# A two-layer decoder trunk on eight cores: another planned order of the first stage, an earlier second input tile, and square before scale

## The chip, the cores and the metric

The kernel runs on the 8 cores of one Trainium2 chip. Each core takes one of eight prompt sequences (2048 tokens, 16 meta tokens put in front) and 16 of 128 sample sequences (4 tokens each), with the same weights. Nothing passes between cores. The metric is the device time of the slowest core in microseconds (us), the median of several runs. TensorE is called PE, VectorE DVE, ScalarE ACT, GpSimd POOL, SyncE SP.

## The reference

```python
def run_trunk(x, rg_conv_in, rg_h_in, sc_in):
    for i in range(DEPTH):                       # 2 layers, d_model 1024
        hn = _rmsnorm(x, norm_mix_pre[i])
        if i % N_MIXERS == 0:                    # layer 0: RG-LRU
            m, cb, hT = _rglru_block(hn, ...)
        else:                                    # layer 1: short gated convolution
            m, cb = _shortconv_block(hn, ...)
        x = x + _rmsnorm(m, norm_mix_post[i])
        f = _swiglu(_rmsnorm(x, norm_ffn_pre[i]), ffn_w_gate[i], ffn_w_up[i], ffn_w_down[i])
        x = x + _rmsnorm(f, norm_ffn_post[i])

def _rglru_block(...):
    gate, xr = split(x @ w_in)                   # 1024 -> 2 x 1024
    xc = causal_conv_width_4(xr) + conv_b
    r, ig = sigmoid(xc @ ga + ga_b), sigmoid(xc @ gx + gx_b)      # four 256 x 256 blocks
    a = exp(-8 * r * softplus(-lam)); u = sqrt(1 - a*a) * ig * xc
    h_t = a_t * h_{t-1} + u_t
    y = (h * gelu(gate)) @ w_out

def _swiglu(x, wg, wu, wd):                      # 1024 -> 2816 -> 1024
    return (silu(x @ wg) * (x @ wu)) @ wd
```

## The kernel before

**Tiles.** A core's 2128 tokens are cut into 6 tiles of 354 or 355, two to a group, three groups. Channels lie on the partitions. One matmul takes a 128x128 block of weights and a tile's 355 columns into one PSUM bank.

**Weights.** They come from memory in slots of 128x2048 through POOL's queue into a ring of 14 slots, `WR`, cast from 32 to 16 bits on the way (0.52 MB written each), 300 fetches in all. A fetch into a used slot waits until PE has done the last matmul that reads it. The fetches go in the order in which `fetch_all` lists them: for group 0 ten slots of the RG-LRU's input and gate weights (`R_FIRST`, slots 0 to 9), four of its output projection (`W_RGO`, slots 10 to 13), then weights of the first FFN.

**Group 0's first stage, here called the ramp.** For each tile: `pre_norm` (ACT squares X into SQ, PE sums with a matrix of ones, ACT makes `RSTD` by Ln and Exp, DVE writes the normed `HNT`), four blocks of `rg_block` and `mixer_out`. The eight blocks are numbered here: unit 0 to 3 of tile 0, unit 4 to 7 of tile 1. One unit has, on PE, 16 matmuls for the convolution's input, 16 for the gelu branch and 8 for the gates; on DVE eight operations of the convolution on PSUM (`AR<-PS,PST`), a product with the input gate, a product with v (v is the square root, made by ACT with Square, Ln and Exp), two scans and the product `G`; on ACT gelu, a copy to 16 bits, four tanh, two exp, and Square, Ln, Exp. Functions of ACT stand in different tables, and a change of table is an instruction of its own.

**Fillers.** After tile 0's mixer and norm, `JF` = 8 FFN units of tile 0 (16 matmuls each, own copies of their weights, lowest rank) may fill PE while tile 1 is still in its units. The next fetches are the full set, slot by slot.

**The order of the work.** `build` lists all operations in program order; class `Plan` (lines 230 to 389) goes through them with its own costs and due times and fixes, before anything runs, each engine's order, the order in which PSUM banks and weight slots are given out, and so which wait stands where. On the chip an engine goes through its own queue in that order. Ties and near ties are shifted by a random offset out of `SEEDS`, one seed a stage. `PN1` is the block of tile 0 after which tile 1's norm is listed, `JA` how many filler weights are fetched before the second copy of the output projection, `X_GATE` the place in `R_FIRST` of the weight whose landing lets SP issue the load of tile 1's X, `TABLE_HOLD` how long the planner puts a change of ACT's table off, `SKEW` by how many units tile 1 follows tile 0 in the short convolution.

**Output projections.** `out_proj` (line 670) is used 24 times: eight banks, each read twice by ACT (scaled into `Y`, squared into `SQ`), DVE folds the squares, PE sums them with ones, ACT makes `RSTD`, DVE scales and adds to X.

Of the kernel before, what the change touches and what calls it, by code (L numbers as in the profile page):

```python
# [7 lines left out]
AF = mybir.ActivationFunctionType  # L8
# [31 lines left out]
W_FF0 = 14  # L40
# [4 lines left out]
W_DN1 = 85  # L45
W_ALL = 96
JF = 8
JA = 4
X_GATE = 5
O_GATE = 1  # L50
W_GATED = 1
SKEW = 7
PRE_FOLD = 0
PRE_HALF = 0
STRONG = 0
XCB_URGENT = 1
CONV_URGENT = 1
GP_U = 0
GP_G = 0
# [1 line left out]
GP_S = 0  # L61
GG0 = (0, 4, 44, 54, 22, 44, 54, 22)
RB0 = (10, 64, 76, 32, 64, 76, 32, 64)
PN1 = 1
PRE_TO = 4
BIAS_R = -100000
CELL = 178
# [99 lines left out]

SEM = {"pe": 0.32, "act": 0.18, "dve": 0.18, "pool": 0.2, "sp": 0.2}
DMA_RATE = {"pool": 190e3, "sp": 230e3}
DMA_BOTH = 60e3  # L170
DMA_LAT = 2.0
TABLE_US = 1.28
TABLE_HOLD = 4
SEEDS = (5674, 0, 66879, 58223, 55177, 31453, 73573, 91806, 63942, 23177, 18211, 40162, 75721, 54175, 84685, 95062)
SPREAD = 12
F_SILU, F_GELU, F_TANH, F_EXP, F_LN = {18}, {11}, {0, 11, 18}, {0, 6}, {6}

# [52 lines left out]
class Plan:  # L230
# [60 lines left out]
    def run(self):  # L291
        for n in self.nodes:
            n.left = len(n.preds)
            for p in n.preds:
                p.succs.append(n)
        cand = {e: [] for e in ENGS}
        for n in self.nodes:
            if n.left == 0:
                cand[n.eng].append(n)
        clock = {e: 0.0 for e in ENGS}  # L300
        dma_free = {"pool": 0.0, "sp": 0.0}
        fams = None
        order = []
        while len(order) < len(self.nodes):
            best = None
            for e in ENGS:
                found = []
                for n in cand[e]:
                    s = max(clock[e], n.ready)
                    taken = []  # L310
                    for b in n.bufs:
                        if b.i is None:
                            got = b.pool.find(b, [i for q, i, _ in taken if q is b.pool], sum(1 for _, _, z in taken if z is b.line))
                            if got is None:
                                s = None
                                break
                            s = max(s, got[0])
                            taken.append((b.pool, got[1], b.line))
                    if s is not None:
                        found.append((s, n))  # L320
                if not found:
                    continue
                first = min(s for s, _ in found)
                if best is not None and best[0] <= first:
                    continue

                def rank(x):
                    s, n = x
                    load = n.fam is not None and fams is not None and not (n.fam & fams)
                    if load and s - n.ready > TABLE_HOLD:  # L330
                        load = False
                    return (-n.strong, load, not n.urgent, all(b.pool.name != "PS" for b in n.bufs), n.prio)
                s, n = min((x for x in found if x[0] <= first + 0.1), key=rank)
                best = (first, s, n)
            assert best is not None, [(e, len(cand[e]), [(c.idx, c.parts[0][2]) for c in cand[e][:4]]) for e in ENGS]
            _, s, n = best
            e = n.eng
            us = n.us
            if n.fam is not None:
                if fams is None or not (n.fam & fams):  # L340
                    us += TABLE_US
                    fams = set(n.fam)
                else:
                    fams = fams & n.fam
            for b in n.bufs:
                if b.i is None:
                    t, i = b.pool.find(b)
                    b.i = i
                    if b.line is not None:
                        b.line.next += 1  # L350
                    for j in range(b.n):
                        b.pool.free[i + j] = None
            clock[e] = s + us
            end = s + us + SEM[e]
            if n.nbytes:
                at = max(s + us, dma_free[e])
                rate = DMA_RATE[e]
                if e == "sp" and dma_free["pool"] > at:
                    rate = DMA_BOTH
                    dma_free["pool"] += n.nbytes / DMA_RATE["pool"]  # L360
                dma_free[e] = at + n.nbytes / rate
                end = dma_free[e] + DMA_LAT
            for b in n.bufs:
                b.left -= 1
                b.end = max(b.end, end)
                if b.left == 0:
                    for j in range(b.n):
                        b.pool.free[b.i + j] = b.end
            n.start, n.end = s, end
            order.append(n)  # L370
            cand[e].remove(n)
            for m in n.succs:
                m.left -= 1
                lag = end if m.eng != e or n.nbytes else clock[e]
                m.ready = max(m.ready, lag - m.lead.get(n.idx, 0.0))
                if m.left == 0:
                    cand[m.eng].append(m)
        return order
# [24 lines left out]
def build(TP):  # L403
# [15 lines left out]
    with ExitStack() as es:  # L419
# [7 lines left out]
        SQ = sb("SQ", [128, 4, 4, W + W % 2], BF16)  # L427
# [104 lines left out]
        def bank(b, n, j=0, lo=0):  # L532
            return lambda: PS[:, b.i + j, lo:n]
# [35 lines left out]
        def fetch_all():  # L569
            fetch(0, R_FIRST, (0, XK(0)[W_GATED:W_GATED + 1]))  # L570
            load_x(0, 1, [slots[(0, R_FIRST[X_GATE])][0]()])
            fetch(0, range(W_RGO, W_FF0), (0, XK(1)) if O_GATE else None)
            fetch(0, range(W_FF0, W_FF0 + JA))
            fetch(0, range(W_RGO, W_FF0))
            fetch(0, range(W_FF0 + JA, W_FF0 + JF))
            for g in range(NGRP):
                fetch(g, range(W_FF0, W_FF1))
                for j in range(FC):
                    if g + 1 < NGRP and j in R_AT:
                        fetch(g + 1, R_AT[j])  # L580
                    fetch(g, [W_FF1 + j])
                fetch(g, range(W_DN1, W_ALL))
                if g + 1 < NGRP:
                    fetch(g + 1, range(W_RGO, W_FF0))
# [9 lines left out]
        def pcol(c, r):  # L594
            return PST[:, c, r:r + 1]
# [74 lines left out]
        def out_proj(g, n, srck, nk, lhs, rhs_of, post_row, yq=None, early=False, last=False):  # L670

            sz = TILES[g * NTILE + n][1]
# [3 lines left out]
            for m in range(KC):  # L676
                b, h = buf("PS", 1, 4), m // 4
                pairs = []
                for k in range(nk):
                    wv, key = lhs(k, m)  # L680
                    pairs.append((wv, rhs_of(k), [key, srck(k)]))
                MM([(bank(b, sz), b(), sz, pairs)], touch=[yq, sq])
                ACTF(lambda h=h, m=m: Y[:, yq.i + h, m % 4, 0:sz], bank(b, sz), AF.Identity, sz, [b()] + PK, [yq(h)], ptr=1, scale=pcol(m, post_row))
                ACTF(lambda h=h, m=m: SQ[:, sq.i + h, m % 4, 0:sz], bank(b, sz), AF.Square, sz, [b()], [sq(m // 2 / 2)])
                if m == 3:
                    fold(sq, 0, 2, 2, sz)
                elif m == 5:
# [359 lines left out]
```

How the kernel before makes its waits and increments, by code:

```python
    def emit(self, name, eng, esem, dsems):  # L143
        def sem_of(k):
            return dsems[k[1]] if isinstance(k, tuple) else esem[k]
        for waits, fn, upd, is_dma in self.q[name]:
            sems = [(sem_of(k), v) for k, v in waits]
            if fn is None:
                for s, v in sems:
                    eng.wait_ge(s, v)
                continue
            attach = None
            if sems and not is_dma:
                attach = sems[0]
                sems = sems[1:]
            for s, v in sems:
                eng.wait_ge(s, v)
            ins = fn(eng)
            if attach is not None:
                ins._wait_ge(attach[0], attach[1])
            if upd is not None:
                if is_dma:
                    ins.then_inc(dsems[upd[1]], 16)
                else:
                    ins.then_inc(esem[upd], 1)
```

## Time and profile before

| | before |
|---|---|
| runs | 1540.64 us, the median of 3 (1539.75 to 1541.24) |
| profiled execution | 1541.4 us; its slowest core, core 6, spans 1539.5 us |
| spans of the other cores | 1532.5 to 1538.1 us |
| busy, core 6 | PE 1472.9, DVE 759.5, ACT 765.3, POOL 158.8 us |
| mean granted TensorE clock, core 6 | 0.980 |
| longest waits of PE | 23.0 us for weights (7 times), 19.6 us for ACT's SQ (10 times), 6.6 us for HNT |

The profile follows core 6. The columns of each kind of row are told with its first group below. An entry in square brackets is the idle time of the engine just before the row and what ended it.

### The profile page before, as it was taken

How to read it: one execution, taken by the hardware profiler on the slowest of the kernel's cores; microseconds unless marked ns; L12 is line 12 of the kernel's file. 1: busy time of each engine (PE TensorE's matmuls, PEld its weight loads, DVE VectorE, ACT ScalarE, POOL GpSimd, SP SyncE). 2: the span in 40 equal slices, each digit the busy share in tenths (PEclk: the TensorE clock that was granted, in tenths of full speed). 3: DMA queues.
4: the chain of work that ended last, by engine and by line, in shares of the span. 5: the costliest groups of instructions: out<-in, count | busy, mean ns of one | idle time of the engine just before them, and what ended most of it. 6: DMA issues, size and time to landing. Idle time of an engine off the chain costs nothing.

```text
span 1539.5 us, 23721 instructions; the slowest of 8 cores (1532.5 to 1539.5 us)
## 1 busy us (share of the span) xinstructions
PE 1472.9 (96%) x9480; PEld 927.7 (60%) x9480; DVE 759.5 (49%) x1322; ACT 765.3 (50%) x1275; POOL 158.8 (10%) x304
## 2 busy tenths in 40 slices
PE   5688999999999999999999999999999999999996
PEld 2344566666566666666666666666666666666664
DVE  4686321376577622732147677872452226664213
ACT  4787312435679844621243579884551133453122
POOL 1011010101011101011010101110101100111100
PEclk9698999999999999999999999999999999999998
DMA  9588795537886566959382869654959726485901
GB/s 173 110 136 140 118 168 94 87 65 134 162 131 125 95 127 122 198 86 165 52 139 54 154 131 148 120 101 93 182 124 157 138 46 113 83 147 82 169 12 76
DMA packets 48206, 182.98 MB, mean 119 GB/s; under 512 B 5344, under 2 KB 5344, under 8 KB 47584
## 3 DMA queue, kind: packets, MB, share of 16 engines
q0 software_dynamic: 43200, 157.31, 61.7%
q1 hardware_dynamic: 4896, 24.16, 4.7%
q8 instruction: 75, 1.23, 0.3%
q14 instruction: 35, 0.29, 0.1%
HBM read 329.58 MB, written 9.14 MB: 220 GB/s over the span
## 4 chain that ended last, share of the span: by engine, by line
PE 87%; DVE 5%; DMA 5%; ACT 2%; issue 1%; POOL 0%; SPq 0%; DVEq 0%; POOLq 0%; ACTq 0%
PE PS L527 87%; DMA WR<-wts 4%; DVE AR L483 2%; DVE HNT L483 1%; DVE Y L483 1%; ACT SQ L483 1%; DVE X L483 1%; ACT AR L483 1%; ACT L483 0%; DMA X<-xin 0%; ACT RSTD L483 0%; DVE G L483 0%; POOL WR L488 0%; ACT Y L483 0%; ACT SIL L483 0%
## 5 line engine op out<-in xcount | busy, mean ns | idle before, releaser
L527 PE MATMUL PS<-HNT,WR 128*128 128x355 bf16 (+4 forms) x6144 | 968.9, 318 | 31.2 <-DMA WR<-wts 23.0
L527 PEld LDWEIGHTS PS<-HNT,WR 128*128 128x128 bf16 x6144 | 604.4, 99 | 384.7 <-DMA WR<-wts 25.9
L527 PE MATMUL PS<-AR,WR 128*128 128x355 bf16 (+1 forms) x2304 | 360.1, 314 | 2.3 <-ACT AR L483 2.3
L527 PEld LDWEIGHTS PS<-AR,WR 128*128 128x128 bf16 x2304 | 222.7, 97 | 131.2 <-ACT AR L483 5.7
L488 POOL DMA_DIRECT2D WR<-wts x300 | 158.6, 531 | 1300.2 <-PE PS L527 1257.7
L483 DVE TENSOR_TENSOR AR<-SIL,PS 128x355 bf16<-128x355 f32 (+1 forms) x264 | 135.4, 523 | 309.7 <-PE PS L527 286.2
L483 ACT ACTIVATE SIL<-PS 128x355 f32<-128x355 f32 (+1 forms) x264 | 120.4, 466 | 317.8 <-PE PS L527 309.3
L483 ACT ACTIVATE Y<-PS,PST 128x355 f32<-128x355 f32 (+1 forms) x192 | 106.7, 556 | 253.4 <-PE PS L527 253.4
L483 ACT ACT_TABLE_LOAD x118 | 151.4, 1283 | 3.1 <-PEq L409 1.1
L483 DVE TENSOR_TENSOR Y<-Y,RSTD 128x1420 f32<-128x1420 f32 (+2 forms) x50 | 78.5, 1574 | 101.2 <-ACT RSTD L483 101.1
L483 DVE TENSOR_TENSOR SQ<-SQ 128x710 bf16<-128x710 bf16 (+3 forms) x72 | 33.8, 469 | 182.2 <-ACT SQ L483 181.3
L527 PE MATMUL PS<-G,WR 128*128 128x355 bf16 (+1 forms) x768 | 121.4, 317 | 2.0 <-DVE G L483 2.0
L527 PEld LDWEIGHTS PS<-G,WR 128*128 128x128 bf16 x768 | 75.4, 98 | 45.1 <-DVE G L483 2.4
L483 DVE SCALAR_TENSOR_TENSOR HNT<-X,PST,RSTD 128x355 bf16<-128x355 f32 (+1 forms) x160 | 81.7, 584 | 30.1 <-ACT RSTD L483 30.0
L483 ACT ACTIVATE SQ<-PS 128x355 bf16<-128x355 f32 (+1 forms) x192 | 88.3, 460 | 0.0
L483 DVE SCALAR_TENSOR_TENSOR AR<-PS,PST,AR 128x355 f32<-128x355 f32 (+2 forms) x144 | 82.8, 575 | 4.9
L483 ACT ACTIVATE AR<-AR 128x710 f32<-128x710 f32 (+3 forms) x96 | 75.4, 793 | 13.5 <-DVE AR L483 11.6
L483 ACT ACTIVATE SQ<-X 128x1420 bf16<-128x1420 f32 (+2 forms) x42 | 55.7, 1333 | 47.6 <-DVE X L483 42.1
L483 DVE SCALAR_TENSOR_TENSOR AR<-AR,PST 128x355 f32<-128x355 f32 (+3 forms) x112 | 59.7, 534 | 26.3 <-ACT AR L483 24.3
L527 PE MATMUL PS<-SQ,ONES 128*128 128x355 bf16 (+1 forms) x264 | 52.2, 330 | 19.7 <-ACT SQ L483 19.6
L483 DVE TENSOR_TENSOR X<-X,Y 128x1420 f32<-128x1420 f32 (+2 forms) x42 | 65.7, 1565 | 1.4
L483 ACT ACTIVATE AR<-PS,HGB 128x355 f32<-128x355 f32 (+1 forms) x96 | 47.3, 556 | 13.8 <-PE PS L527 13.5
(46 smaller groups left out, 433.3 us busy)
## 6 DMA issues: line engine op xcount, KB each, us to landing
WR<-wts POOLq DMA_DIRECT2D x300, 512.0 KB, 9.3
yout<-X SPq DMA_DIRECT2D x10, 710.0 KB, 10.3
Y<-xin SPq DMA_DIRECT2D x8, 710.0 KB, 10.3
HNT<-xin SPq DMA_DIRECT2D x4, 1420.0 KB, 12.7
X<-xin SPq DMA_DIRECT2D x4, 355.0 KB, 6.0
X<-xin SPq DMA_DIRECT2D x2, 710.0 KB, 12.7
yout<-X SPq DMA_DIRECT2D x4, 355.0 KB, 2.3
PST<-pst SPq DMA_DIRECT2D x1, 460.0 KB, 8.2
```

The source lines that it names most:

```text
L483: return getattr(e, method)(*[now(a) for a in args], **{k: now(v) for k, v in kw.items()})
L488: return e.dma_start(out=now(out), in_=now(in_))
L527: return e.matmul(out(), now(lhsT), now(rhs), start=a, stop=z)
```

## The change

The first stage gets another planned order. The planner's rate for POOL's transfers before 65 us is 170e3 bytes a us instead of 190e3 (`DMA_FIRST`); its hold on ACT's table changes is 5 instead of 4 us before 130 us of its own time; tile 1's X is issued when the first weight has landed instead of the sixth (`X_GATE`); tile 1's norm is listed after block 0 instead of block 1 (`PN1`); two instead of four filler weights are fetched ahead of the second copy of the output projection (`JA`); the 16-bit copy in a unit has no special rank; all seeds but one are new. In every `out_proj` each bank is squared first and scaled second. `SKEW` goes from 7 to 8, which lists the same units in the same order (the eighth unit of tile 0 stands before the first of tile 1 either way).

```diff
-JA = 4
-X_GATE = 5
+JA = 2
+X_GATE = 0
...
-SKEW = 7
+SKEW = 8
...
-XCB_URGENT = 1
+XCB_URGENT = 0
...
-PN1 = 1
+PN1 = 0
...
+DMA_FIRST = 170e3
...
-SEEDS = (5674, 0, 66879, 58223, 55177, 31453, 73573, 91806, 63942, 23177, 18211, 40162, 75721, 54175, 84685, 95062)
+HOLD_RAMP = 5
+RAMP = 130.0
+SEEDS = (97594, 40420, 94052, 50292, 89923, 41042, 73422, 32762, 96954, 95560, 8152, 90123, 29593, 54175, 9253, 71989)
...
-                    if load and s - n.ready > TABLE_HOLD:
+                    if load and s - n.ready > (TABLE_HOLD if s > RAMP else HOLD_RAMP):
...
                 rate = DMA_RATE[e]
+                if e == "pool" and at < RAMP / 2:
+                    rate = DMA_FIRST
...
-            fetch(0, range(W_FF0, W_FF0 + JA))
+            fetch(0, range(W_FF0, W_FF0 + min(JA, JF)))
             fetch(0, range(W_RGO, W_FF0))
-            fetch(0, range(W_FF0 + JA, W_FF0 + JF))
+            fetch(0, range(W_FF0 + min(JA, JF), W_FF0 + JF))
...
+                ACTF(lambda h=h, m=m: SQ[:, sq.i + h, m % 4, 0:sz], bank(b, sz), AF.Square, sz, [b()], [sq(m // 2 / 2)])
                 ACTF(lambda h=h, m=m: Y[:, yq.i + h, m % 4, 0:sz], bank(b, sz), AF.Identity, sz, [b()] + PK, [yq(h)], ptr=1, scale=pcol(m, post_row))
-                ACTF(lambda h=h, m=m: SQ[:, sq.i + h, m % 4, 0:sz], bank(b, sz), AF.Square, sz, [b()], [sq(m // 2 / 2)])
```

**Place 1: DVE in the ramp, from unit 3's convolution to tile 1's norm.** Before. `AR<-PS,PST` is unit 3's convolution, the scans are `AR<-AR,HST` (a scan is printed as SCALAR_TENSOR_TENSOR here), `HNT<-X` is tile 1's norm:

```order
L483 TENSOR_SCALAR AR<-PS,PST 128x355
L483 SCALAR_TENSOR_TENSOR AR<-PS,PST,AR 128x355 x3
L483 SCALAR_TENSOR_TENSOR AR<-AR,HST 128x355 x2
L483 COPY HST<-AR 128x2
L483 TENSOR_TENSOR G<-AR 128x710
L483 TENSOR_TENSOR AR<-AR 128x2x355
L483 SCALAR_TENSOR_TENSOR AR<-AR,HST 128x355 x2
L483 COPY HST<-AR 128x2
L483 TENSOR_TENSOR G<-AR 128x710
L483 SCALAR_TENSOR_TENSOR AR<-AR 128x2x355 x2
L483 SCALAR_TENSOR_TENSOR HNT<-X,PST,RSTD 128x355 x8
```

The same place of the changed kernel, beginning with unit 0's product with v:

```order
L488 TENSOR_TENSOR AR<-AR 128x2x355
L488 SCALAR_TENSOR_TENSOR AR<-AR,HST 128x355 x2
L488 COPY HST<-AR 128x2
L488 TENSOR_TENSOR G<-AR 128x710
L488 SCALAR_TENSOR_TENSOR AR<-AR 128x2x355
L488 TENSOR_SCALAR AR<-PS,PST 128x355
L488 SCALAR_TENSOR_TENSOR AR<-PS,PST,AR 128x355 x3
L488 TENSOR_SCALAR AR<-PS,PST 128x355
L488 SCALAR_TENSOR_TENSOR AR<-PS,PST,AR 128x355 x3
L488 SCALAR_TENSOR_TENSOR HNT<-X,PST,RSTD 128x355 x8
L488 COPY HSAV<-HNT 128x24
```

Unit 0's scans and product stand ahead of unit 3's convolution instead of behind it, and tile 1's norm directly behind that convolution. Unit 1's scans and product and two products with the input gate have moved from ahead of the norm to behind it.

**Place 2: the end of the ramp, PE.** Before. `PS<-HNT` x64 are four fillers, `PS<-G` x64 is tile 1's `mixer_out`:

```order
L527 MATMUL PS<-AR,WR 128x355 x8
L527 MATMUL PS<-SQ,ONES 128x355 x8
L527 MATMUL PS<-HNT,WR 128x355 x64
L527 MATMUL PS<-G,WR 128x355 x64
L527 MATMUL PS<-HNT,WR 128x355 x16
L527 MATMUL PS<-SQ,ONES 128x355 x3
L527 MATMUL PS<-HNT,WR 128x355 x80
```

The changed kernel there:

```order
L532 MATMUL PS<-HNT,WR 128x355 x16
L532 MATMUL PS<-AR,WR 128x355 x4
L532 MATMUL PS<-HNT,WR 128x355 x48
L532 MATMUL PS<-G,WR 128x355 x64
L532 MATMUL PS<-HNT,WR 128x355 x16
L532 MATMUL PS<-SQ,ONES 128x355 x3
L532 MATMUL PS<-HNT,WR 128x355 x80
```

Three fillers stand ahead of tile 1's `mixer_out` instead of four. In POOL's queue the fetches that begin with the slot of the last filler before that `mixer_out` (changed kernel) or of the first (before) are these; d1 and so on name the ring's slots. Before:

```order
L488 DMA WR<-wts 128x2048 [waits d1,s_pe]
L488 DMA WR<-wts 128x2048 [waits d3,s_pe]
L488 DMA WR<-wts 128x2048 [waits d0,s_pe]
L488 DMA WR<-wts 128x2048 [waits d5,s_pe]
L488 DMA WR<-wts 128x2048 [waits d10,s_pe]
L488 DMA WR<-wts 128x2048 [waits d11,s_pe]
L488 DMA WR<-wts 128x2048 [waits d12,s_pe]
```

The changed kernel:

```order
L493 DMA WR<-wts 128x2048 [waits d1,s_pe]
L493 DMA WR<-wts 128x2048 [waits d3,s_pe]
L493 DMA WR<-wts 128x2048 [waits d5,s_pe]
L493 DMA WR<-wts 128x2048 [waits d2,s_pe]
L493 DMA WR<-wts 128x2048 [waits d10,s_pe]
```

The last row of each is the fetch of the weight of FFN unit 8, which both tiles use. Before it is the seventh from the first filler's slot on; in the changed kernel it is the fifth from the third filler's.

**Place 3: PE at the end of group 0's last FFN and of group 1's.** `PS<-AR` is the down projection, `PS<-SQ,ONES` the sums of squares, `PS<-G` the next group's `mixer_out`. Before:

```order
L527 MATMUL PS<-SQ,ONES 128x355 x11
L527 MATMUL PS<-G,WR 128x355 x64
```

The changed kernel:

```order
L532 MATMUL PS<-SQ,ONES 128x355 x3
L532 MATMUL PS<-G,WR 128x355 x16
L532 MATMUL PS<-SQ,ONES 128x355 x8
L532 MATMUL PS<-G,WR 128x355 x48
```

The eight sums of the pre-norm now stand behind the first 16 matmuls of the mixer, and the three of the down projection stand first.

## Rows read from the trace of the kernel before

**Rows 1.** Stretches: start:end, length, each engine's busy us (count), granted clock, DMA share, GB/s.

```profile
core 6: us, PE busy (x) PEld busy (x) DVE busy (x) ACT busy (x) POOL busy (x), PEclk, DMA share, GB/s
20.00:30.00 10.00, 7.00 (x36) 3.85 (x35) 7.00 (x12) 3.24 (x6) 0.00 (x0) 0.86 1.05 167
35.00:45.00 10.00, 3.40 (x23) 1.94 (x20) 6.44 (x10) 9.26 (x14) 0.00 (x0) 0.80 1.02 231
0.00:60.00 60.00, 35.45 (x168) 17.92 (x168) 29.88 (x60) 31.57 (x46) 7.75 (x18) 0.89 0.91 166
100.00:130.00 30.00, 22.17 (x108) 10.37 (x106) 26.44 (x37) 27.42 (x41) 3.70 (x7) 0.77 0.93 149
160.00:610.00 450.00, 446.57 (x2913) 284.92 (x2912) 215.68 (x358) 236.50 (x386) 47.02 (x89) 1.00 0.67 118
```

**Rows 2.** Timeline of PE in the ramp: start, us, what, count [idle before].

```profile
26.08 1.50 PE L527 MATMUL PS<-HNT,WR 128*128 128x358 bf16 x8 [3.00 <-DMA WR<-wts]
...
45.52 6.56 PE L527 MATMUL PS<-HNT,WR 128*128 128x355 bf16 x24 [7.12 <-DMA WR<-wts]
...
123.69 13.50 PE L527 MATMUL PS<-HNT,WR 128*128 128x355 bf16 x64 [3.12 <-DVE HNT L483]
137.02 9.97 PE L527 MATMUL PS<-G,WR 128*128 128x355 bf16 x64
...
157.68 11.23 PE L527 MATMUL PS<-HNT,WR 128*128 128x355 bf16 x64 [5.35 <-DMA WR<-wts]
```

**Rows 3.** Timeline of SP and of POOL: loads of tile 1's X, weight fetches.

```profile
32.15 0.83 SPq L488 DMA_DIRECT2D X<-xin  x2
...
48.15 2.12 POOL L488 DMA_DIRECT2D WR<-wts  x4 [35.00 <-DMA X<-xin]
...
130.86 0.54 POOL L488 DMA_DIRECT2D WR<-wts  x1 [15.36 <-PE PS L527]
...
145.09 0.53 POOL L488 DMA_DIRECT2D WR<-wts  x1 [1.93 <-PE PS L527]
```

**Rows 4.** Timeline of DVE in the ramp.

```profile
27.62 0.65 DVE L483 TENSOR_SCALAR AR<-PS,PST 128x355 f32<-128x355 f32 x1 [2.22 <-PE PS L527]
...
36.00 0.65 DVE L483 TENSOR_SCALAR AR<-PS,PST 128x355 f32<-128x355 f32 x1 [1.05 <-PE PS L527]
...
43.78 0.90 DVE L483 TENSOR_TENSOR AR<-AR 128x710 f32<-128x710 f32 x1 [2.02 <-ACT AR L483]
52.11 0.65 DVE L483 TENSOR_SCALAR AR<-PS,PST 128x355 f32<-128x355 f32 x1 [7.43 <-PE PS L527]
...
59.70 0.89 DVE L483 TENSOR_TENSOR AR<-AR 128x710 f32<-128x710 f32 x1
...
63.35 1.70 DVE L483 SCALAR_TENSOR_TENSOR AR<-AR 128x710 f32<-128x710 f32 x2
67.22 4.09 DVE L483 SCALAR_TENSOR_TENSOR HNT<-X,PST,RSTD 128x355 bf16<-128x355 f32 x8 [2.17 <-ACT RSTD L483]
...
135.45 0.89 DVE L483 TENSOR_TENSOR G<-AR 128x710 bf16<-128x710 f32 x1
```

**Rows 5.** Timeline of ACT: the table change before the first filler's silu.

```profile
129.62 1.28 ACT L483 ACT_TABLE_LOAD   x1
```

**Rows 6.** Timeline of ACT and of PE where groups meet.

```profile
620.33 0.56 ACT L483 ACTIVATE Y<-PS,PST 128x355 f32<-128x355 f32 x1 [0.92 <-PE PS L527]
620.78 0.46 ACT L483 ACTIVATE SQ<-PS 128x355 bf16<-128x355 f32 x1
...
622.68 1.24 PE L527 MATMUL PS<-SQ,ONES 128*128 128x355 bf16 x7 [1.79 <-ACT SQ L483]
...
1107.74 1.23 PE L527 MATMUL PS<-SQ,ONES 128*128 128x354 bf16 x7 [1.77 <-ACT SQ L483]
```

**Rows 7.** Timeline of ACT and of PE at the end of the kernel.

```profile
1527.07 0.46 ACT L483 ACTIVATE SQ<-PS 128x354 bf16<-128x354 f32 x1
...
1527.58 0.47 PE L527 MATMUL PS<-SQ,ONES 128*128 128x354 bf16 x2 [0.85 <-ACT SQ L483]
```

## The prediction, made before the changed kernel had run

> **What bounds the kernel now.** First the page: PE is busy for 1472.9 of 1539.5 us of the slowest core, DVE and ACT for half of it, so the kernel is PE's work plus PE's holes. Then PE's busy time by stretch shows where the holes are [rows 1]: in 0 to 60 us PE has worked 35.45 us, in 100 to 130 us 22.17 us, both at a lowered clock (0.89, 0.77), while in 160 to 610 us it is busy for 446.57 us at 1.00. There a matmul takes 446.57 / 2913 = 0.153 us. Up to 157.68 us PE has issued 574 matmuls (the numbered order), which at 0.153 us are 88 us: the ramp loses 70 us, all the rest of the kernel under 10. Third the waits inside the ramp. PE stands 3.00 us for the third weight block, 7.12 us for the ninth, and 5.35 us at the end for the weight of FFN unit 8 [rows 2]. DVE is the engine that hands work on in between: it is idle for 2.22, 1.05, 2.02, 7.43 and 2.17 us between 25 and 67 us, then nearly full until the last `G` at 136.3 us [rows 4], 0.7 us ahead of tile 1's `mixer_out` (137.02 us). Last the two places where groups meet, 1.79 and 1.77 us each [rows 6], and the end, 0.85 us [rows 7].
>
> **Part 1, tile 1's X earlier.** SP issues it at 32.15 us, and POOL's next fetches, which wait for it, go out at 48.15 us [rows 3]. The changed kernel issues it when the first weight is there, about 15.8 us. The ten weights still have the same queue; what X takes from it I read at the ninth weight. PE begins with it at 45.52 us; the sixth had landed by 32.1 us (X hangs on it, 32.15). Three weights in 13.4 us; alone a weight takes 0.524 MB / 167 GB/s = 3.1 us [rows 1], three 9.4 us. So X costs the queue about 4 us. Now the first weights pay it, those behind it not: the third lands at 26.1 + up to 4 = 30, the sixth at 36, the ninth at 45.5 as before (X is ahead of it either way), the tenth near 48.
>
> The row of 35 to 45 us, in which both queues run, shows 231 GB/s against 167 for POOL's alone. The Trainium skill (DMA: Bandwidth & Descriptors, Rules for kernel authors) says that spreading transfers over issuing engines doesn't help bandwidth. By it X's 1.45 MB would cost 1.45 / 167 = 8.7 us and the third weight would land at 35; the sum would be up to 5 us worse. The measurement decides against it here, since the two kinds of transfer together moved more.
>
> **Part 2, DVE's order up to tile 1's norm (place 1).** I walk DVE. Unit 1's convolution starts at 27.62 + 4 = 31.6, unit 2's at 36.00 + 4 = 40.0 and ends after 4.9 us (eight operations) at 44.9. Unit 0's product with v no longer waits for ACT: its exp, Ln chain now stands ahead of the next gelu instead of behind it. Product, two scans, `G` and the product with the gate follow at once: 0.8 + 1.8 + 0.1 + 0.8 + 0.9 = 4.4, up to 49.3. Unit 3's convolution needs 24 matmuls after the ninth weight. Before they took 45.52 to 52.11 at a fallen clock after 7.12 us of standing; now PE has work up to about 42 us, and they take between 24 x 0.153 = 3.7 (49.2) and 6.6 (52.1). I take 50.0, since the pause is half as long. The convolution ends at 54.9, tile 1's norm runs 55.0 to 59.1. Before it ended at 71.3, but DVE had done more by then: the pieces from 59.70 to 65.05 us (a product, two scans, `G`, two products with the gate), 5.35 us. Like for like it is 64.4 against 71.3: **6.9 us gained**. It comes from the hole of 7.43 us, now filled with unit 0's tail, and from the wait for `RSTD`. Bounds: with the convolution at 52.1 it is 4.8; with DVE's idle 3.6 us between 100 and 130 us (30 less 26.44 busy) [rows 1] gone as well it is 10.5.
>
> Between there and the last `G` the same work stands on DVE in both orders, so `G` comes at 136.3 - 6.9 = 129.4 us. ACT has to keep up: between 100 and 130 us it was busy for 27.42 of 30 us [rows 1], and I count one table change more (16 instead of 15 up to the fillers' silu) at 1.28 us [rows 5]. I take that as hidden; if not, it is rival B.
>
> The Trainium skill (ScalarE: Activation LUTs, What ACT_TABLE_LOAD costs) gives a drain of 1.38 us on top of the load, 2.66 us a switch. In the trace the load's 1.28 us are all: the operation behind starts 0.02 us after it. By the page the additional change would cost 2.7 us instead of 1.3.
>
> **Part 3, the end of the ramp (place 2).** PE's last filler before `mixer_out` and the last `G` set its start: 129.6 us instead of 137.02, but with 48 instead of 64 matmuls of fillers done, 16 x 0.153 = 2.4 us of work left for later. What PE waits for next is the weight of FFN unit 8. Before, it was the seventh transfer from the one issued at 130.86 us, and it was there at 157.6: 26.8 us = 7 x 3.1 + 4.9 (issue, first bytes, landing) [rows 2, 3]. Now it is the fifth from the slot of the third filler, free at 129.6: 129.6 + 0.4 + 4.9 + 5 x 3.1 = 150.4. PE itself reaches that point at 129.6 + (574 - 459) x 0.153 = 147.2, so it stands 3.2 us instead of 5.35. At that point 574 matmuls are done in both kernels: 157.7 - 150.4 = **7.3 us gained**. The next weight is one transfer later, 153.5, against 16 matmuls or 2.4 us (152.8): 0.7 us back. After that both tiles use each weight (4.9 us against 3.1), and the queue gets ahead. The ramp: **6.6 us**. The bounds of part 2 give 4.5 and 10.2.
>
> **Part 4, square before scale, and place 3.** ACT reads each bank in `Y` 0.56 and `SQ` 0.46 with starts 0.45 us apart. Of 24 projections PE waits openly for the last square in three. At the end of the kernel the square now starts 0.45 us earlier, and the scale is done before `RSTD` is: **0.45 us**. Where groups meet, the wait came from sums that needed ACT's square of half of X, issued behind Y and SQ; those eight sums now stand behind 16 matmuls (2.4 us). In front are three sums that need the last square: ready at 620.33 + 0.46 = 620.8 where PE is done at 620.1, 0.6 us of standing instead of 1.79. **1.2 us, twice: 2.4 us.** Elsewhere the swap moves nothing that PE waits for: a bank is free when both reads are done. Lower bound 0: the three sums wait for DVE's fold too. The other new seeds shift operations of DVE and ACT at places where PE has work; nothing there is priced, with 1 us either way for the range.
>
> **The sum.** 6.6 + 0.45 + 2.4 = 9.5 us off the profiled 1541.4 us (span 1539.5 and 1.9 around it): 1531.9. The profiled run was 0.8 us above the median: **1531.1 us**.
>
> **Rivals.**
> A, X doesn't get through. ACT's square of tile 1's first half now stands ahead of unit 0's exp. If X came in only after all ten weights (nine are queued ahead of it, four were before; that X landed about when they ended at 47 speaks for it), its first half would be there at 49, ACT would stand from 35 to 49, and unit 0's product would follow at 49 + 1.4 + 1.3 + 1.2 + 2.5 = 55.4 instead of 44.9. The 10.5 us are more than the 6.9 gained: the ramp ends 3.6 us later and the additional table change adds 1.3, less 2.85 of part 4; with the clock falling once more (2 us) this is 1540.6 + 4.1 = 1544.7. It decides against the change from a first half later than about 45 us. Against it: the 231 GB/s from 35 on show X moving while weights were still queued.
> On this the Trainium skill (DMA: Bandwidth & Descriptors, Queues, rings and completion order) says that each engine takes turns between the queue rows at packet granularity. By that rule X gets through, and the 231 GB/s agree.
> B, ACT takes DVE's place. Third filler and last `G` both hang on ACT (silu behind the table change at 129.62, v of unit 7 before it). If the exp chains start only 3.5 us earlier, the ramp gives 3 us: 1540.6 - 3 - 2.85 = 1534.8.
> C, the ramp gives nothing: tile 1's norm still stands behind all four convolutions of tile 0, and the weights set that. Only part 4 is left: 1537.8.
> D, DVE's later waits shrink as well, as tile 1's work is there earlier: the ramp gives its upper bound of 10.2 and the sum is 1540.6 - 10.2 - 2.85 = 1527.6.
>
> **Chances.** Forecast 50%, B 20%, D 12%, C 11%, A 5%, and 2% for new waits after the ramp that cost more than all this gives. I leave out half of A's and of D's outer side: 1526.5 to 1538.5. A measurement of this kernel tells 0.2%, 3.1 us, from no change. Faster than that: forecast, B, D and a third of C, 0.86; within it: 0.09; slower: 0.05.
>
> **What would show it.** Right: SP's load of X at about 16 us; `HNT<-X` of tile 1 on DVE at 55 (before 67.2); no hole over 6 us on DVE after 50 us; tile 1's `mixer_out` on PE at about 130; its wait for a weight near 147 to 150; no wait of 1.8 us where groups meet; PE full at 1.00 from 154 on. Wrong: ACT standing for X at 35 us (A); `mixer_out` at 133 or later with ACT as the releaser of the filler before it (B); the norm of tile 1 at 60 or later (C); a wait of PE after 160 us that wasn't there (the other stages' seeds).

## The result, and the profile after

The changed kernel takes 1537.54 us (median of 11 runs), the kernel before in the same series 1541.12 us. The ratio is 0.9975, with a 95% interval of [0.9967, 0.9984]: faster by 0.25%, 3.6 us between these medians, where 9.5 were forecast. The profiled run took 1537.58 us, its slowest core (core 7) 1536.0. In some executions of every kernel here the cores of one die or of both ran at a lower granted clock and took longer; all ratios, and from here on all other figures, leave such dies out (the medians are then 1537.4 and 1540.6 us).

The first stage went as worked out. Stretches, then PE's timeline (start, us, what, count [idle before]) of core 7 after:

```profile
core 7: us, PE busy (x) PEld busy (x) DVE busy (x) ACT busy (x) POOL busy (x), PEclk, DMA share, GB/s
20.00:30.00 10.00, 3.83 (x21) 2.04 (x20) 4.72 (x8) 1.56 (x2) 0.00 (x0) 0.87 1.03 231
35.00:45.00 10.00, 6.88 (x43) 3.80 (x41) 8.18 (x14) 9.85 (x14) 0.00 (x0) 0.97 1.03 173
0.00:60.00 60.00, 37.27 (x179) 19.14 (x180) 34.27 (x69) 33.81 (x48) 7.74 (x18) 0.91 0.95 179
100.00:130.00 30.00, 19.95 (x92) 10.62 (x93) 28.09 (x40) 25.63 (x35) 2.13 (x5) 0.77 0.75 134
160.00:610.00 450.00, 443.91 (x2900) 283.21 (x2898) 215.08 (x359) 233.78 (x386) 48.00 (x91) 1.00 0.68 118
```

```profile
29.10 2.27 PE L532 MATMUL PS<-HNT,WR 128*128 128x358 bf16 x7 [6.17 <-DMA WR<-wts]
...
45.20 1.07 PE L532 MATMUL PS<-HNT,WR 128*128 128x355 bf16 x3 [2.11 <-DMA WR<-wts]
...
72.59 1.67 PE L532 MATMUL PS<-AR,WR 128*128 128x355 bf16 x5 [5.54 <-ACT AR L488]
...
129.24 10.26 PE L532 MATMUL PS<-G,WR 128*128 128x355 bf16 x64
...
150.34 1.07 PE L532 MATMUL PS<-HNT,WR 128*128 128x355 bf16 x3 [3.07 <-DMA WR<-wts]
```

Against [rows 1, 2]: the stretch in which X and the weights move together (231 GB/s) is now 20 to 30 us, not 35 to 45. The third weight that PE uses (it is the fourth in the queue) is there at 29.10 (before 26.08), the ninth at 45.20 (45.52), and PE stands 2.11 us for it in place of 7.12. Tile 1's `mixer_out` starts at 129.24, not 137.02, and the weight of FFN unit 8 comes at 150.34, not 157.68. SP and DVE, which answer to [rows 3, 4]:

```profile
15.36 1.07 SPq L493 DMA_DIRECT2D X<-xin  x2
```

```profile
44.68 0.89 DVE L488 TENSOR_TENSOR AR<-AR 128x710 f32<-128x710 f32 x1
...
50.38 0.65 DVE L488 TENSOR_SCALAR AR<-PS,PST 128x355 f32<-128x355 f32 x1 [1.16 <-PE PS L532]
...
55.25 4.08 DVE L488 SCALAR_TENSOR_TENSOR HNT<-X,PST,RSTD 128x355 bf16<-128x355 f32 x8
...
127.33 0.89 DVE L488 TENSOR_TENSOR G<-AR 128x710 bf16<-128x710 f32 x1
```

DVE's hole of 7.43 us is filled, unit 3's convolution starts at 50.38 and tile 1's norm at 55.25 instead of 67.22. ACT changes its table at 123.52 us for the filler's silu (before 129.62, [rows 5]), again in 1.28 us; the whole kernel has 119 table changes, one more than before. Where groups meet and at the end, PE:

```profile
616.15 0.48 PE L532 MATMUL PS<-SQ,ONES 128*128 128x355 bf16 x2 [0.41 <-ACT SQ L488]
616.47 2.61 PE L532 MATMUL PS<-G,WR 128*128 128x355 bf16 x16
618.91 1.38 PE L532 MATMUL PS<-SQ,ONES 128*128 128x355 bf16 x8
...
1104.18 0.48 PE L532 MATMUL PS<-SQ,ONES 128*128 128x355 bf16 x2 [0.41 <-ACT SQ L488]
...
1524.04 0.48 PE L532 MATMUL PS<-SQ,ONES 128*128 128x354 bf16 x2 [0.41 <-ACT SQ L488]
```

The waits of 1.79, 1.77 and 0.85 us [rows 6, 7] are 0.41 each.

So all that the sum counts is there, and yet some 60% of it is gone at the end. Two waits stand out. PE of core 7 after, at 403 us and at 870 us:

```profile
403.58 8.80 PE L532 MATMUL PS<-HNT,WR 128*128 128x355 bf16 x48 [4.83 <-DMA WR<-wts]
...
865.66 1.54 PE L532 MATMUL PS<-HNT,WR 128*128 128x355 bf16 x9 [0.17 <-DVE HNT L488]
870.11 4.27 PE L532 MATMUL PS<-HNT,WR 128*128 128x355 bf16 x16 [2.90 <-DMA WR<-wts]
874.22 5.99 PE L532 MATMUL PS<-G,WR 128*128 128x355 bf16 x38
```

The same places in the kernel before (core 6):

```profile
408.02 2.61 PE L527 MATMUL PS<-HNT,WR 128*128 128x355 bf16 x16 [0.73 <-DMA WR<-wts]
412.81 4.27 PE L527 MATMUL PS<-HNT,WR 128*128 128x355 bf16 x16 [2.18 <-DMA WR<-wts]
...
871.76 3.99 PE L527 MATMUL PS<-HNT,WR 128*128 128x355 bf16 x25 [0.17 <-DVE HNT L483]
875.58 9.67 PE L527 MATMUL PS<-G,WR 128*128 128x355 bf16 x62
```

At 403 us one wait of 4.83 us stands where there were 0.73 and 2.18. At 870 us there is a wait of 2.90 us that before doesn't have on any core, and 16 matmuls behind it take 4.27 us in place of 2.6 (granted clock 0.66 in 870 to 875 us). Both are waits for a weight of the layer-1 FFN. Here is PE's order at the first place, with the two seeds of these stages set back (-) and as it is in the changed kernel (+); `d` with a number is the semaphore of a weight's slot:

```
-L532 MATMUL PS<-HNT,WR 128x355 [waits s_act,d3]
+L532 MATMUL PS<-HNT,WR 128x355 [waits s_act,d2]
...
-L532 MATMUL PS<-HNT,WR 128x355 [waits s_act,d2]
+L532 MATMUL PS<-HNT,WR 128x355 [waits s_act,d3]
```

Slot 2 holds the kernel's fetch number 86, slot 3 number 83 (counted from 0). By the records of core 7's transfers 83 had landed at 393.7 us and 86 at 403.5. With the new seed PE takes 86 first (matmul 2178, counted from 0) and 83 sixteen matmuls later. At 870 us it is fetch 176, issued at 855.7 and landed at 870.1, while 172 lay there from 852.2 on and is used 80 matmuls later.

Counting matmuls makes kernels comparable. The table gives the start of three matmuls in us, mean over the cores of the profiled run (slowest core in brackets), and the mean length of the two stretches that hold the first and the second wait:

| kernel | 574 | 2119 | 9478 | 2119 to 2234 | 5183 to 5354 |
|---|---|---|---|---|---|
| before | 154.1 (157.7) | 392.7 (395.7) | 1523.4 (1527.6) | 20.3 | 27.2 |
| after | 148.4 (151.3) | 386.9 (389.6) | 1516.5 (1524.0) | 20.6 | 29.8 |

The mean core is 6.9 us ahead at the end, the slowest 3.6. The cores 0 and 1, 2 and 3, 4 and 5, 6 and 7 part in pairs: by 13, 9, 9 and 9 us after (before by 5, 4, 4 and 7). The one that trails meets both waits in full: cores 0, 2, 5 and 7 have 3.5 to 5.1 us between the two matmul starts around the first and 3.0 to 3.4 around the second, the others 0.2 to 1.9 and 0.2 to 1.3.

The two waits don't cost alike. At the first place the kernel before also waited, for fetch 86 and the one behind it, sixteen and thirty-two matmuls later than the changed kernel does; the wait has moved and merged, and the stretch is 0.3 us longer in the mean. At the second place before had no wait: PE had matmuls with fetch 172 and others to do while 176 was on its way. There the stretch grows by 2.6 us in the mean, and on the four cores that trail from 27.2 us to between 31.7 and 32.1.

### The profile page after: what moved, and what is told of

It reads as the page before. It is cut to its first block, busy times and chain, and to the rows that moved or that the text cites. A ratio compares the mean times of both kernels' runs of the same rounds, so it can differ in the third digit from the quotient of the medians.

```text
span 1536.0 us, 23687 instructions; the slowest of 8 cores (1519.6 to 1536.0 us)
## 1 busy us (share of the span) xinstructions
PE 1470.2 (96%) x9480; PEld 929.5 (61%) x9480; DVE 759.6 (49%) x1322; ACT 766.8 (50%) x1276; POOL 158.7 (10%) x304
## 4 chain that ended last, share of the span: by engine, by line
PE 88%; DMA 6%; ACT 3%; DVE 2%; issue 0%; POOL 0%; SPq 0%; POOLq 0%; DVEq 0%; ACTq 0%
PE PS L532 88%; DMA WR<-wts 5%; ACT AR L488 2%; ACT L488 1%; DVE AR L488 1%; DVE HNT L488 0%; DVE X L488 0%; DVE Y L488 0%; DMA X<-xin 0%; ACT RSTD L488 0%; POOL WR L493 0%; ACT SQ L488 0%; DVE G L488 0%; ACT SIL L488 0%; SPq L493 0%
## 5 line engine op out<-in xcount | busy, mean ns | idle before, releaser
L532 PEld LDWEIGHTS PS<-HNT,WR 128*128 128x128 bf16 x6144 | 604.9, 99 | 382.7 <-DMA WR<-wts 27.2
## 6 DMA issues: line engine op xcount, KB each, us to landing
HNT<-xin SPq DMA_DIRECT2D x4, 1420.0 KB, 14.2
```

The source lines that it names most:

```text
L532: return e.matmul(out(), now(lhsT), now(rhs), start=a, stop=z)
```

## The experiments

The theory T: the new seeds of the two FFN stages make PE use a weight before others that stand ahead of it in the fetch queue, and this takes back what the ramp gives. The rival R1: the earlier ramp itself shifts the cores of a pair against each other, and that makes the late weights, whatever the order. To compare all runs, the table gives the median, over single dies (four cores each), of the span of the die's slowest core; such a span is some 2 to 3 us shorter than the time of a run. e5 to e8 are read on cores 0 to 3, beside the kernel before on the same four, so they have no ratio. The series of after did not record the spans of the kernel before.

| kernel | dies | us | before, same chip | difference | ratio of all eight cores |
|---|---|---|---|---|---|
| after | 20 | 1534.6 | - | - | 0.9975 [0.9967, 0.9984] |
| e1 | 12 | 1530.0 | 1538.7 | -8.7 | 0.9947 [0.9932, 0.9961] |
| e2 | 8 | 1544.1 | 1538.7 | +5.4 | 1.0035 [1.0020, 1.0050] |
| e3 | 12 | 1533.7 | 1538.7 | -5.0 | 0.9966 [0.9952, 0.9979] |
| e4 | 17 | 1538.3 | 1538.7 | -0.4 | 1.0005 [0.9986, 1.0024] |
| e5 | 7 | 1533.5 | 1541.8 | -8.3 | - |
| e6 | 8 | 1538.9 | 1541.8 | -2.9 | - |
| e7 | 7 | 1539.1 | 1541.8 | -2.7 | - |
| e8 | 10 | 1533.7 | 1541.8 | -8.1 | - |
| e9 | 16 | 1529.9 | 1538.2 | -8.3 | 0.9962 [0.9927, 0.9998] |
| e10 | 22 | 1533.4 | 1538.2 | -4.8 | 0.9989 [0.9960, 1.0017] |
| e11 | 22 | 1533.3 | 1538.2 | -4.9 | 0.9966 [0.9947, 0.9986] |
| e12 | 16 | 1537.4 | 1538.2 | -0.8 | 1.0016 [0.9980, 1.0051] |

**e1, the two seeds set back.**

```
-SEEDS = (97594, 40420, 94052, 50292, 89923, ..., 96954, 95560, 8152, ...)
+SEEDS = (97594, 40420, 94052, 50292, 55177, ..., 96954, 23177, 8152, ...)
```

> The kernel after with two of its sixteen seeds set back to those of before: the ones of the layer-1 FFN of group 0 (55177) and group 1 (23177). Theory T (the new seeds make PE use a weight that is fetched later first, at matmul 2178 and at 5199): the 4.8 us wait near 403 us shrinks to the 2.9 us in two pieces that before shows, the 2.9 us wait near 870 us and the half clock behind it vanish, and the median is 1532 to 1534.5, 0.997 to 0.998 of the kernel after. Rival R1 (the earlier ramp shifts the cores against each other and the memory they share makes the late weights, whatever the order): waits of the same sum come at these or other places and the time stays at 1537.5 +- 1.

Measured: 1532.7 us (1531.0 to 1535.5), in T's range and outside R1's. The trailing core (6), at both places:

```profile
400.77 2.61 PE L532 MATMUL PS<-HNT,WR 128*128 128x355 bf16 x16 [0.99 <-DMA WR<-wts]
405.43 4.20 PE L532 MATMUL PS<-HNT,WR 128*128 128x355 bf16 x16 [2.05 <-DMA WR<-wts]
...
862.99 3.98 PE L532 MATMUL PS<-HNT,WR 128*128 128x355 bf16 x25 [0.17 <-DVE HNT L488]
866.81 9.97 PE L532 MATMUL PS<-G,WR 128*128 128x355 bf16 x64
```

The wait at 870 us is gone on all cores, the other is back to two pieces (3.0 us). Matmul 9478 starts at 1514.2 in the mean (1518.7 on the slowest core). The stretch 2119 to 2234 takes 20.6 us as in after, the stretch 5183 to 5354 takes 27.2 on every core. So nearly all of the gain comes from the second place. The time falls by about 5 us against after, more than the mean core gains (2.3), because the second wait fell on the trailing cores in full. The two seeds also move other matmuls up to number 6193; e5 and e9 below leave all of them where they are.

**e2, the two new seeds in the kernel before.** It is the same edit the other way.

> The kernel before with only these two seeds new (89923, 95560), nothing else changed. T: a wait of 2 to 3 us near 878 us that before does not have, one wait of about 4 us near 411 us in place of 0.7 and 2.2, and 1543 to 1545.5 us in all. R1: no wait near 878 us on the slowest core and 1541 +- 1.

It took 1546.5 to 1547.1 us, above the range of T. Its slowest core (5):

```profile
407.28 7.95 PE L527 MATMUL PS<-HNT,WR 128*128 128x355 bf16 x41 [2.88 <-DMA WR<-wts]
...
875.65 4.93 PE L527 MATMUL PS<-HNT,WR 128*128 128x355 bf16 x16 [3.12 <-DMA WR<-wts]
```

Without any change in the first stage both waits are there, and the pairs part by 8, 5, 15 and 11 us. As in after, the first place costs little (20.6 us against 20.3) and the second much (30.4 against 27.2). R1 falls.

**e5 and e9, the queue follows PE's order.** All seeds of after stay, and so does the order of PE's matmuls; only weights change places in the queue.

```
-                    fetch(g, [W_FF1 + j])
+                    fetch(g, [W_FF1 + SWAP.get((g, j), j)])
+SWAP = {(0, 5): 6, (0, 6): 5, (1, 1): 2, (1, 2): 1}
```

> The kernel after with all its seeds, but two pairs of weights change places in the fetch queue: units 5 and 6 of group 0's layer-1 FFN, units 1 and 2 of group 1's. PE's matmuls stay in the order of after. T (only that the queue's order and PE's order of use cross): the 4.8 us wait near 403 us falls to at most 2.9 in all, the 2.9 us wait near 870 us is gone, the stretch of matmuls 5183 to 5354 takes 27.2 us in the mean over the cores as in e1 (29.8 in after), and the time is 1532 to 1534.5. Rival R3 (the seeds cost in another way, by the operations of DVE and ACT that they shift): 1536.5 to 1538.5.

> The kernel of e5 once more, beside runs of the kernel before, for a ratio over all eight cores (e5 could be read on four). T: ratio to before 0.994 to 0.9955, 1532 to 1534, the same as e1's 0.9947. R3 (the seeds cost in another way): 0.997 to 0.998, as after.

Both are 8.3 us faster than before by the table, and e9's median is 1532.2 us, in T's range. e9's ratio is not: 0.9962 is above the 0.9955 that T allowed, and its interval also holds the 0.9975 of after, so the ratio alone decides nothing. The spans do: the 16 dies of e9 lie at 1531.1 us or below, the 20 of after at 1533.1 or above. The trailing core (3) of e9:

```profile
401.74 2.61 PE L533 MATMUL PS<-HNT,WR 128*128 128x355 bf16 x16 [1.28 <-DMA WR<-wts]
406.55 3.78 PE L533 MATMUL PS<-HNT,WR 128*128 128x355 bf16 x16 [2.20 <-DMA WR<-wts]
...
864.11 3.99 PE L533 MATMUL PS<-HNT,WR 128*128 128x355 bf16 x25 [0.17 <-DVE HNT L489]
867.93 9.97 PE L533 MATMUL PS<-G,WR 128*128 128x355 bf16 x64
```

The stretch 5183 to 5354 is back at 27.2 us on all cores of e9, the stretch 2119 to 2234 takes 20.1. The first wait is not down to the 2.9 us expected: it has 3.5 in two pieces here, and 4.9 on core 1 of e5. This is the decisive run all the same: with the new seeds and PE's order untouched the cost is gone when the weight is fetched in its turn, so R3 falls too. Only both pairs together were swapped; that the second carries nearly all of it is read from the stretches. e1 and e9 are 5 us faster than the changed kernel, and no run is faster.

**e3 and e4, the two parts alone.** e3 is the first stage of after with the other seeds and the order of the two reads of before; e4 is the kernel before with only this edit:

```
+                ACTF(lambda h=h, m=m: SQ[:, sq.i + h, m % 4, 0:sz], bank(b, sz), AF.Square, ...)
                 ACTF(lambda h=h, m=m: Y[:, yq.i + h, m % 4, 0:sz], bank(b, sz), AF.Identity, ...)
-                ACTF(lambda h=h, m=m: SQ[:, sq.i + h, m % 4, 0:sz], bank(b, sz), AF.Square, ...)
```

> The first stage alone as in the kernel after (its seed, the fetch order, X loaded at the first weight, the norm's place, the planner's rate and table hold); scale before square and the other fifteen seeds as before. T: the 6.6 us of the ramp arrive whole, 1534 to 1535.5. R1: the ramp's gain is given back by weight waits of the trailing cores, 1537.5 to 1539.

> The kernel before with only the two reads of each bank in the other order, square first. By the prediction's sum: 0.45 us at the kernel's end and 1.2 us at each of two places where groups meet, 1538.2 in all (the wait of 1.8 us there under 0.7). Rival R2 (that gain needs other changes too, or is lost among the weight waits): 1540.5 to 1541.5 and the waits of 1.8 us where groups meet still there.

e3: 1535.8 us, 0.3 us above T's range and below R1's; matmul 574 at 149.7 in the mean. e4 missed: 1541 us, no gain. But the gain is in its trace; core 7, where groups meet and at FFN unit 8:

```profile
157.00 1.37 PE L527 MATMUL PS<-HNT,WR 128*128 128x355 bf16 x4 [4.92 <-DMA WR<-wts]
...
621.85 0.48 PE L527 MATMUL PS<-SQ,ONES 128*128 128x355 bf16 x2 [0.41 <-ACT SQ L483]
```

Matmuls 3560 to 3640 take 12.8 us in the mean in place of 14.2, 6700 to 6760 take 9.7 in place of 11.1, the rest to the end 413.9 in place of 414.4: 3.3 us gained. Matmul 574, however, starts at 156.6, 2.5 us later than before. So R2 is right that the gain is lost, but not about the way: the waits where groups meet are gone, and the loss is in the first stage, where the planner now also puts 22 of PE's matmuls (between numbers 336 and 378) in another order. Whether the swapped reads or this other order costs the 2.5 us isn't shown.

**e10, e1 without the swapped reads.**

> e1 with each bank scaled first and squared second again. The prediction prices the order of the two reads at 1.2 us at each of the two places where groups meet and 0.45 us at the end: 1535.5, the standing where groups meet up from 0.7 to 2.1 us between two matmul starts, and the first stage as in e1 (matmul 574 at 148.0 in the mean). Rival R5 (as in e4 the swap costs the first stage what it gives later): matmul 574 is 1 to 2.5 us earlier without it and the time is 1532.5 to 1534.

Core 3 has its old wait again:

```profile
615.40 1.24 PE L532 MATMUL PS<-SQ,ONES 128*128 128x355 bf16 x7 [1.79 <-ACT SQ L488]
```

In the new first stage the swap costs nothing: matmul 574 at 148.5 without it, 148.0 and 148.9 with it (e1, e9), so R5 falls. 1533.4 us against 1530.0 of e1 is 3.4 us for the swap, where the prediction said 2.85.

**e7 and e11, pieces of the ramp.** e1 with `X_GATE = 5` (X at the sixth weight), and e1 with `HOLD_RAMP = 4`; in both the planner then orders the first stage anew.

> e1 with only X of tile 1 loaded at the sixth weight again, as before (the planner orders the first stage accordingly: of table changes it makes what it then needs). If X's early load is what gains in the ramp: the third weight lands 3 us earlier (26 us), tile 1's norm on DVE again begins 5 us or more later than at 55 us, matmul 574 starts at 152 to 154 us in the mean over the cores in place of 148.0, and the time is 1536 to 1539. Rival: the gain is from the order alone (norm before the last convolutions, table hold), and X early only costs the first weights: 148 +- 1 at matmul 574 and 1532 +- 1.

> e1 with the planner's table hold in the first stage at 4 us again, in place of 5: ScalarE may then leave its table earlier. If the hold is what lets unit 0's tail go ahead: matmul 574 in the mean 1.5 to 3 us later than e1's 148.0 and 1534 to 1536. Rival: X's early load and the norm's place carry the ramp, the hold nothing: 148 +- 0.7 and 1532.7 +- 1.

e7, core 1, PE and DVE:

```profile
25.33 2.14 PE L532 MATMUL PS<-HNT,WR 128*128 128x358 bf16 x8 [2.92 <-DMA WR<-wts]
...
45.03 4.87 PE L532 MATMUL PS<-HNT,WR 128*128 128x355 bf16 x16 [7.05 <-DMA WR<-wts]
```

```profile
69.75 4.09 DVE L488 SCALAR_TENSOR_TENSOR HNT<-X,PST,RSTD 128x355 bf16<-128x355 f32 x8 [2.07 <-ACT RSTD L488]
```

The third weight lands 3.8 us earlier than on core 7 of after, the ninth at the same time, tile 1's norm comes 14 us later, and matmul 574 starts at 155.6 us against 150.3 in e5 on the same cores. That is later than the 152 to 154 expected: with X late, and the order that the planner then makes, the ramp's gain is gone (5.3 us). e11: matmul 574 at 151.9, ACT loads its table 20 times up to 150 us where e9 does it 18 times, and PE's longest wait for ACT there is 8.4 us where e9 has 5.5 (core 1):

```profile
75.48 2.55 PE L532 MATMUL PS<-AR,WR 128*128 128x355 bf16 x8 [8.44 <-ACT AR L488]
```

The hold is worth 3.3 us (1533.3 against 1530.0 of e1) and at matmul 574 3.9, where at most 3 were expected. X early and the hold overlap; they aren't two gains to be added.

**e8, the other seeds.** After with seeds 1 to 15 as before.

> The kernel after with all fifteen seeds behind the first stage's as in before (e1 sets back two of them). The prediction priced the others at nothing, within 1 us: 1532.7 +- 1, ratio to before 0.994 to 0.9955, and matmul 9478 at 1514 +- 1 in the mean over the cores. Rival: the other thirteen seeds hold gains of their own: 1534 to 1536.

1533.7 us against 1533.5 of e5 on the same cores, where matmul 9478 starts at 1518.1 and 1518.8 in the mean: the other thirteen seeds are worth nothing that these runs can tell.

**e6 and e12, tries at the wait that is left.** Even e1 stands 3 us for weights at 400 us.

```
-R_AT = {2: [0, 1, 8], 6: [2, 3], 10: [4, 5, 9], 14: [6, 7]}
+R_AT = {4: [0, 1, 8], 8: [2, 3], 12: [4, 5, 9], 16: [6, 7]}
```

> e1 (old seeds in the two FFN stages) with the ten recurrent weights of the next group put into the queue two FFN units later (after units 4, 8, 12, 16 in place of 2, 6, 10, 14). T: the weights that PE waits for at matmuls 2194 to 2234 are then one to three places nearer in the queue; matmuls 2119 to 2234 take 18 us in the mean over the cores in place of 20.5 in e1, the trailing core of each pair stands under 1 us there, and the time is 1529 to 1531.5. Rival R4 (the late recurrent weights push the next group's mixer behind, and PE then waits at the group's end, or the pair's queue just moves its wait to another unit): 1532 to 1536.

> e1 with the early loads of the next group's X (2.9 MB a group on SP's queue, from 361 us on in e1) held until the weight of the fifth layer-1 FFN unit has landed. If these loads are what slows the weights of the first FFN units (one in 5.3 us in place of 3.1 on the trailing core from 364 to 378 us): matmuls 2119 to 2234 take 18 to 19 us in the mean in place of 20.6, the cores of a pair part by under 4 us there, and the time is 1529.5 to 1531.5. Rival R6 (the next group's mixer is now late, and PE or DVE waits for it further on; the planner's own estimate is 1.3 us longer): 1533 to 1536.

Both missed. In e6 the weight that stands behind the next group's is now a later one, and core 3 waits for it in one piece:

```profile
413.33 6.09 PE L532 MATMUL PS<-HNT,WR 128*128 128x355 bf16 x24 [5.54 <-DMA WR<-wts]
```

Matmuls 2119 to 2234 take 21.4 us against 21.9 in e5 on the same cores, and 5354 to 6700 take 208.6 against 205.9. e12, which adds to the early loads of X a wait for a weight, takes 20.7 us from 2119 to 2234 (e1: 20.6) and gets new waits on the way to group 2, where the stretch 5354 to 6700 grows from 205.6 to 211.6 us; two of them on core 3:

```profile
989.23 7.48 PE L532 MATMUL PS<-HNT,WR 128*128 128x355 bf16 x48 [1.05 <-ACT SIL L488]
...
1019.25 2.92 PE L532 MATMUL PS<-HNT,WR 128*128 128x355 bf16 x18 [0.60 <-ACT SIL L488]
```

The waits moved as R4 and R6 said, but both kernels are slower than even these allowed: e6 is 2.9 us faster than before and e12 0.8, which puts them at about 1538 and 1540 us. In e6 PE's order is that of e1 and only the queue differs, so the wait just goes to another weight. e12 also moves PE's order.

What slows the weights before this place can be read from the traces. The DMA rows of core 6 of e1, with the next group's X under way (364 to 379 us) and without it (379 to 401 us), give megabytes and the share of the 16 engines' time; `q0` carries the weights, `q1` X:

```profile
q0 software_dynamic: 442, 1.61, 67.3%
q1 hardware_dynamic: 288, 1.45, 32.2%
...
q0 software_dynamic: 1034, 3.78, 104.1%
```

X takes a third of the engines' time, and there the weights land 4.9 us apart in the mean (364.0, 369.4, 374.4 and 378.8 us) where without X they land about 3.1 apart. In e12 X starts later (384.3 us on core 0) and slows later weights instead: there they come 3.3 us apart from 364 to 387 us and then at 391.8, 397.2 and 401.1. The loads were moved onto the weights that PE waits for next, so e12 doesn't show that they are harmless.

## Why the prediction was wrong

**Parts 1 to 3, the ramp: right.** Third weight 29.1 us (30 predicted), ninth 45.2 (45.5), unit 3's convolution 50.4 (50.0), norm 55.25 (55.0), `mixer_out` 129.2 (129.6), FFN unit 8 at 150.34 (150.4) after 3.07 us of standing (3.2). From 157.68 to 150.34 are the 7.3 us gained. Rivals A to D fall. The time of 1537.5 us is close to C's 1537.8, but C's mechanism, a ramp that gives nothing, isn't what happened. The like-for-like walk along DVE carried this; e7 and e11 show that it rests on two things, X early and the table hold. `mixer_out` at 129.2 is in part luck, though: the last `G` ended at 128.2, not 129.4, and what set the start was the filler before it, which ACT's silu let go at 125.4 and whose 16 matmuls took 4.0 us in place of 2.6:

```profile
125.43 4.01 PE L532 MATMUL PS<-HNT,WR 128*128 128x355 bf16 x16 [3.79 <-ACT SIL L488]
```

That is the wait of rival B, without its delay.

The price of X was right and the reason given for it wrong. The prediction set the 231 GB/s against the Trainium skill and concluded that two kinds of transfer together move more. The DMA rows of the kernel before, first 20 to 30 us, then 35 to 45, say otherwise:

```profile
q0 software_dynamic: 459, 1.67, 105.5%
...
q0 software_dynamic: 285, 1.04, 61.4%
q1 hardware_dynamic: 235, 1.24, 39.3%
```

The 16 engines were full either way (all queues 1.05 and 1.02). A megabyte of weights takes 6.3 us of all engines' time (5.9 beside X), one of X 3.2; the weights are counted by the 16-bit bytes written, half of what is read. X's 1.45 MB at 3.2 us a megabyte make 4.6 us, near the 4 that the ninth weight gave, and not 8.7. So the trace agrees with the sentence of the Trainium skill that spreading transfers over issuing engines doesn't help bandwidth (DMA: Bandwidth & Descriptors, Rules for kernel authors): both queues shared one full set of engines. The 8.7 us came from pricing X at the rate of the weights.

The additional table change didn't show on the path, though PE now stands 5.5 us for ACT at 72.6 us, which the prediction hadn't foreseen; DVE had work meanwhile, and `G` wasn't late. One reading was off without consequence: "all the rest of the kernel under 10" leaves out the 12 us from the last matmul to the end; from 160 us on PE is busy for 1359.3 of some 1379.5 us.

**Part 4, places and end: right in the new first stage.** 1.4 + 1.4 + 0.5 us measured, 1.2 + 1.2 + 0.45 predicted; e10 gives 3.4 in all. "Elsewhere the swap moves nothing that PE waits for" is false in general: e4, with the order that the planner then made, lost 2.5 us in the ramp.

**The step that failed** is the last sentence of part 4: "The other new seeds shift operations of DVE and ACT at places where PE has work; nothing there is priced, with 1 us either way for the range." The seeds of the two layer-1 FFN stages shift PE's own order of FFN units, and that order crosses the queue of weights. There PE isn't covered: while only one tile is ready it uses a weight every 16 matmuls (2.45 us) where the queue brings one in 3.1, and ten weights of the next group stand in the same queue. The kernel before had 2.9 us of standing at the first of these places in its trace, which the prediction didn't price. The term, put at nothing with 1 us either way, measured 5 us of time (1537.4 against 1532.2 to 1532.7 us in e9 and e1), five times its allowance. By the stretches nearly all of it is the second crossing, where before had no wait (2.6 us in the mean, 4.5 to 4.9 on the trailing cores); the first adds at most 0.5 in the mean. Without the term the sum holds: 9.2 us on the mean core of e1 (1523.4 to 1514.2), 8.9 on the slowest, 9.5 predicted. The prediction did list the sign, "a wait of PE after 160 us that wasn't there (the other stages' seeds)", but gave new waits after the ramp 2%, and only for such as take more than all the rest.

A second, smaller error is in the measure: the sum was made on one core. Late weights don't hit the mean core but the trailing one of each pair, and the time is the slowest core's. Against e1, after loses 2.3 us on the mean core and 5 in the time.

## What to carry over

When a change reorders an engine that reads prefetched data, put its order of first use beside the order of the fetch queue and look at every place where the order of use changed. A crossing alone is no loss: in every kernel here PE uses FFN weights before those of the next group that stand ahead of them, mostly without a wait, and the first new crossing only moved a wait that was there. The costly one made PE want a weight before it could land, with work left undone that had its weight. A gain at the start is kept only if the later waits on that queue were checked; two swaps in the queue gave back 5 us here. Read such waits on the trailing core of each pair. And before you price one transfer at another's rate, look at how each is counted.

## What the runs showed of the hardware

- Two cores that are neighbours by number drift apart, and which one trails changes from run to run. The distance was largest in the two kernels with the late weight at 870 us: 4 to 7 us before, 9 to 13 after, 5 to 15 in e2, 4 to 7 in e1.
- In the stretches read here in which weights flowed without a stop the DMA engines were full (share 1.02 to 1.05), with or without a load by SP beside them. Per counted megabyte the cast weights took 6.3 us of all 16 engines' time, X 3.2. So a load by SP raised the traffic shown from 167 to 231 GB/s, at 35 us before and at 20 us after, and still delayed the weights.
- With X of the next group under way a weight landed every 4.9 us in the mean where 3.1 is usual (e1, core 6, 364 to 379 us), and near 400 us a weight took up to 21 us from issue to landing with others ahead of it.
- PE's granted clock was 0.66 in the 5 us after it had stood 2.90 us: 16 matmuls took 4.27 us in place of 2.6. The wait cost more than half as much again.
